# Two strip groups of a pair moved together at the pair's end, in the stored-expert stage of a trunk-layer kernel

## The edit

Both groups of a pair get the place 12 (after the last result, r = 11); before, the first had 6 (after r = 5) and the second 12. By the same number, GpSimd issues the first group's four gathers after the sixth dot row's fetch, directly ahead of the second group's four, and VectorE makes the first group's next masks after the add of r = 11 rather than of r = 6 (`min(at + 1, NY)`). The work itself stays as it is.

```diff
     def groups_of(s):
 
         first = (s - 1) * RATE
-        return [(g, (g - first + 1) * NY // RATE) for g in range(first, first + RATE) if 0 <= g < GROUPS_G]
+        return [(g, NY) for g in range(first, first + RATE) if 0 <= g < GROUPS_G]
```

## The program it belongs to

```
e    = (i1 * PEER_NKEYS + i2).reshape(T, PEER_HEADS * PEER_TOPK)
gate = softmax(cv).reshape(T, PEER_HEADS * PEER_TOPK)
act  = gelu(einsum('ted,td->te', u_tab[e], xb))
coef = gate * act
return einsum('te,ted->td', coef, v_tab[e])
```

## Where the time went without the edit

| what | value |
|---|---|
| profiled execution | 4228.35 us, span 4226.7 us |
| mean granted TensorE clock | 0.943 of full speed |
| TensorE matmul busy, whole span | 3779.7 us (89%) |
| VectorE busy, whole span | 2922.2 us (69%) |
| GpSimd busy, whole span | 1465.8 us (35%) |
| adds of the stage (L2376), first and last start | 2970.6 and 4188.5 us |

### One profiled run, no edit

One profiled execution on the slowest core, in us unless ns is written; L12 is line 12 of the kernel. 1 busy time (PEld: TensorE's weight loads), 2 busy tenths in 40 slices (PEclk: granted clock), 3 DMA queues, 4 the chain that ended last, 5 costly groups with the idle time before them and its releaser, 6 DMA issues. The chain is left out here.

```text
span 4226.7 us, 60870 instructions
## 1 busy us (share of the span) xinstructions
PE 3779.7 (89%) x21957; PEld 3319.6 (79%) x21957; DVE 2922.2 (69%) x6424; ACT 1052.4 (25%) x1899; POOL 1465.8 (35%) x1174
## 2 busy tenths in 40 slices
PE   4999899888798899999899989998788888889996
PEld 3989788886698899999899989997555655556664
DVE  3653344436311898989799849998788888888776
ACT  4543222224211222222344322221111111111112
POOL 0220244431100000000000025554777777776652
PEclk6999999999899999999999999999899889889998
DMA  4111211214321333333377768888999999999885
GB/s 161 36 41 54 75 51 53 68 31 164 107 90 45 123 117 114 122 110 113 115 195 199 192 224 306 316 305 278 355 380 373 373 373 376 369 372 347 333 332 190
DMA packets 475099, 843.15 MB, mean 199 GB/s; under 512 B 225536, under 2 KB 293376, under 8 KB 473088
## 3 DMA queue, kind: packets, MB, share of 16 engines
q0 software_dynamic: 121680, 447.27, 28.2%
q1 hardware_dynamic: 353200, 393.06, 27.6%
HBM read 718.85 MB, written 121.37 MB: 199 GB/s over the span
## 5 line engine op out<-in xcount | busy, mean ns | idle before, releaser
L2436 PE MATMUL stored_pv<-peer_xh 128*128 128x512 f32 x1200 | 510.6, 426 | 144.8 <-DVE peer_y L2376 128.0
L2376 DVE TENSOR_TENSOR peer_y<-peer_y,stored_pv 128x512 f32<-128x512 f32 x600 | 399.7, 681 | 143.2 <-PE stored_pv L2438 143.1
L2437 PE MATMUL stored_pv<-peer_xl,peer_xh 128*128 128x512 f32 x1200 | 498.0, 415 | 0.0
L2438 PE MATMUL stored_pv<-peer_xh,peer_xl 128*128 128x512 f32 x1200 | 494.0, 412 | 0.0
L2286 POOL DMA_INDIRECT stored_rows<-in_peer_v,peer_idx x384 | 414.0, 1078 | 212.8 <-issue 111.4
L2436 PEld LDWEIGHTS stored_pv<-peer_xh 128*128 128x128 f32 x1200 | 243.6, 203 | 280.7 <-issue 189.6
L1797 PE MATMUL topk_pu<-peer_xh,topk_Uh 128*128 128x384 f32 x1152 | 396.9, 345 | 43.1 <-DVE topk_Ul L1784 43.1
L1798 PE MATMUL topk_pu<-peer_xl,topk_Uh 128*128 128x384 f32 x1152 | 395.2, 343 | 0.0
L1799 PE MATMUL topk_pu<-peer_xh,topk_Ul 128*128 128x384 f32 x1152 | 394.1, 342 | 0.0
L2323 ACT ACTIVATE peer_xh<-stored_Vr 128x1024 fp32r<-128x1024 f32 x100 | 105.0, 1050 | 915.6 <-PE stored_pv L2438 909.1
L2438 PEld LDWEIGHTS stored_pv<-peer_xh,peer_xl 128*128 128x128 f32 x1200 | 242.6, 202 | 56.0
(11 more groups left out here) (372 smaller groups left out, 9147.8 us busy)
## 6 DMA issues: line engine op xcount, KB each, us to landing
stored_Vr<-in_peer_v SPq DMA_DIRECT2D x100, 512.0 KB, 6.6
gates<-gates_G SPq DMA_DIRECT2D x48, 1024.0 KB, 11.2
stored_C<-acts SPq DMA_DIRECT2D x100, 384.0 KB, 6.6
stored_G<-gates SPq DMA_DIRECT2D x100, 384.0 KB, 8.3
topk_Ur<-in_peer_u SPq DMA_DIRECT2D x74, 512.0 KB, 3.5
acts<-topk_act SPq DMA_DIRECT2D x144, 192.0 KB, 1.9
scan_w<-in_w_mod SPq DMA_DIRECT2D x16, 1024.0 KB, 7.2
gates_Ur<-in_peer_u POOLq DMA_DIRECT2D x28, 512.0 KB, 4.6
```

The lines of the kernel that those rows point to most:

```text
L2376: nc.vector.tensor_tensor(dst, dst, pv[r % RING][:], ALU.add).then_inc(y_added, 1)
L2436: mm(pv[r % RING][:], Ch[p][j][:, t], Vh[p][j][:, cols], start=(j == 0), stop=False)
L2437: mm(pv[r % RING][:], Ch[p][j][:, t], Vl[p][j][:, cols], start=False, stop=False)
L2438: last = mm(pv[r % RING][:], Cl[p][j][:, t], Vh[p][j][:, cols], start=False, stop=(j == 1))
```

## Measured

Slower: a run takes 3.0% more time than it did.

The changed kernel takes 4356.86 us, the median of four runs (4352.01 to 4361.3), against 4230.45 us before (4220.98 to 4232.37): a ratio of 1.0303 with a 95% interval of 1.0283 to 1.0324. It is 3% slower. The profiled execution has a span of 4359.6 us where it was 4226.7, so 132.9 us have to be found.

The account below looks back on a forecast made before the run. VectorE and the transfers were taken to bound the 32 pairs with dots, TensorE the later ones. At most 31 us from the masks, halved to some 16, and near zero later gave 4215 us, range 4180 to 4258.

Parts of the forecast that it names:

- the price of the eight gathers: GpSimd, pairs with dots: eight row gathers take 11 us where 5.5; 4280 us if dots wait 1.5 us more; slower 0.23.
- The waits for dot rows may only change places: Pairs with dots: three dot rows no longer fetched behind the first group's gathers, an argument against the slower case; no size.
- The gain on the masks: VectorE, pairs with dots: first group's masks, 1.0 us a pair, fill waits for TensorE; at most 31 us over 31 pairs.
- The transfers as a limit: Pairs with dots: DMA engines at 0.95 leave at most 5% of the stretch, so half the gain counts, some 16 us.
- The pairs without dots: Later pairs: TensorE is busy almost throughout at full clock and keeps its sum, so the change is near zero.

## Looking back

### Why the prediction was wrong

**The main cause.** The change kept the work and lost 3% because one number sets the place of a strip group on three engines, and on GpSimd it put eight row gathers in a row between the fetch that waits for a pair's sixth dot and the fetch for the next pair's fourth. (A dot is one of VectorE's six products a pair with gathered rows of `peer_u`, which have three buffers.) The fourth dot then waits for its row in every pair but the first: these waits are 316.6 us in all, before 82.0. With six buffers for the rows in place of three, and every order as in the changed kernel, they are 3.3 us and the kernel takes 4237.2 us where it took 4356.86; the kernel before, with six buffers, takes 4187.46 us. With GpSimd's order alone put into the kernel before, and nothing moved on TensorE or VectorE, it took 4331.44 us against 4226.87, a loss of 104.6 us where the whole change lost 126.4. There the loss came through another wait, TensorE's for the rows of the group that it still used in the middle of the pair (213.3 us), so the two losses are not parts of one sum. With the moves on TensorE and VectorE alone, GpSimd's order of before and a third row buffer, it took 4249.55 us against 4229.31.

**The step that failed: the price of the eight gathers.** The prediction saw this mechanism, and held it to be the less likely way: the gathers would take 11 us in a row where it was 5.5, and if the dots then waited 1.5 us more a pair than the masks save, 4280 us. The mechanism was right and the size was not: a pair took 31.0 us where it was 26.7, so the loss was 4.3 us a pair, net of all that was saved. The 1.5 us was not worked out from anything. What was missed is that the four added gathers stand in a loop that had no slack. Before, in one pair: from the first dot's start to the second's end 3.58 us, from there over two fetches and two gate products to the gathers 8.20, four gathers 5.77, the next pair's fetch and its landing 8.56; together 26.11 us, which is what the pair took. After, in one pair: fourth dot to the end of the sixth 8.4 us, fetch 3.0, eight gathers 13.2, fetch and landing 8.5; together 33.0 us, which is again what the pair took. On average over 30 pairs the gathers' part grew from 5.8 to 12.4 us, the part ahead of it shrank from 11.8 to 10.0, and the last fetch with its landing went from 9.1 to 8.8, so the row was fetched later and did not take longer to land. Rows of the trace before would have given the new loop: 7.6 us from a fourth dot to the end of the sixth (3521.49 to 3529.11), 1.0 for the masks that move in between, 1.2 for a fetch, 11.0 for eight gathers and 8.6 for the last fetch and its landing, an estimate of 29.4 us against 26.1, or some 105 us over 32 pairs.

**"The waits for dot rows may only change places".** They did change places, from a pair's first dot to its fourth. But the first dot's wait (1.69 and 2.48 us in two pairs before) came from a fetch behind four gathers, and the fourth's (10.66 and 11.48 us in two pairs after) from one behind eight, ahead of which GpSimd also has to wait for the sixth dot. In all, the dots waited (316.6 - 82.0) / 32 = 7.3 us more a pair; part of that came back as shorter waits elsewhere.

**The gain on the masks was there and did not count.** The prediction expected up to 1.0 us a pair from making the first group's masks where VectorE waits for TensorE. VectorE's adds did wait less for TensorE, 28.0 us where it was 59.0 in the stretch from 3000 to 3800 us. But VectorE then waited for dot rows instead, because the loop through GpSimd and not VectorE's own work set the length of a pair, already before the change: with six buffers for dot rows the kernel before took 39.4 us less. The moves alone, with the gathers spread as before, show it: the loop with four gathers was still there (27.5 us in one pair), the wait for dot rows rose to 164.4 us, and the kernel took 20 us more, not the 16 us less that the prediction counted. In that run one buffer of gates was also filled in two pieces a row; what that costs by itself was not tried, and where the 20 us come from stays open.

**The transfers as a limit.** The prediction halved its gain because the transfers, at a share of 0.95 in the pairs with dots, left little room. They were not the limit of the changed kernel: they fell to 0.89 and from 371 to 322 GB/s while every engine waited. Nor were 371 GB/s all that they could do in the kernel before: with six buffers for dot rows it moved 393 to 396 GB/s from 3040 to 3440 us, and took 4187.46 us.

**What held.** The pairs without dots changed little, as predicted: 359.4 us against 366.6 us from the last dot to the last add.

**A second loop.** Once the dot rows come early, the changed order still cost 49.7 us (4237.2 against 4187.46 us, both with six buffers). Its cause is the masks: made at the pair's end in two buffers, the second masks wait for TensorE's second group, 103.1 us in all, ahead of the sixth dot and so ahead of the next gathers. With four mask buffers the time was 4191.83 us. TensorE's own wait for gathered rows was then still 106.9 us, so it does not by itself set the time there. Where the rows come later still it closes the loop again: in the changed kernel with the second group's gathers issued only in the pair that uses them, the masks waited 301.0 us between 3000 and 3960 us, and the kernel took 4512.59 us.

### What to carry to other kernels

When an engine works through a fixed order that issues transfers and also waits for buffers to come free, write down each loop that runs through it (buffer freed, everything issued in between, landing, use, buffer freed) and sum it from rows; where a loop has no slack it sets the period, as here before and after, and bunching issues inside it lengthens it even though their total stays. Before a place in the schedule is moved, look at every engine that reads that number: here the order on GpSimd alone cost 104.6 us, and the moves on the other two engines together some 20 us. When a wait is taken away, name the next loop before counting the gain: with the wait for dot rows gone, the loop through the masks was the next one here.

### What was not expected of the hardware

```profile
3474.76 5.05 DVE L2352 TENSOR_TENSOR peer_xl<-stored_Vr,peer_xh 128x1024 fp32r<-128x1024 f32 x1
3479.73 0.68 DVE L2379 TENSOR_TENSOR peer_y<-peer_y,stored_pv 128x512 f32<-128x512 f32 x1
```

The subtraction ended only after both products had, about 1 us later. The Trainium skill says on the same page, in the section "SBUF: two separate sides", that whichever of the two starts first keeps the port for its whole instruction and the other one is blocked. That would give a long wait here, but by the records the subtraction began 0.3 us ahead of the products and outlasted both of them, so the rule is not shown cleanly. Such long instructions count as busy time in the profile: if they are waits, a busy share of VectorE or GpSimd in this stage holds some waiting.
